# Attention: keys of the biased heads with the other sign, and the sink as a column of the score tiles

### What is the reference?

```python
def _window_gqa_latent(q, k, v, k_ctx, v_ctx, sink):
    ...
    s_loc = jnp.einsum('bnqkgd,bnjkd->bnkgqj', qb, kb).astype(jnp.float32) * scale
    s_loc = jnp.where(mask, s_loc, -jnp.inf)
    s_ctx = jnp.einsum('bnqkgd,bjkd->bnkgqj', qb, k_ctx).astype(jnp.float32) * scale
    sink_col = jnp.broadcast_to(sink.astype(jnp.float32).reshape(1, 1, A_KV_HEADS, G, 1, 1),
                                s_loc.shape[:-1] + (1,))
    p = jax.nn.softmax(jnp.concatenate([s_loc, s_ctx, sink_col], axis=-1), axis=-1)
    ...

def _neighbourhood_latent(q, k, v, k_ctx, v_ctx, rpb):
    ...
    bias = jnp.transpose(rpb[:, jnp.asarray(dr), jnp.asarray(dc)], (1, 0, 2, 3)).astype(jnp.float32)
    s_loc = jnp.einsum('bnqhd,bnjhd->bnhqj', qb, kg).astype(jnp.float32) * scale + bias
    s_loc = jnp.where(jnp.asarray(mask)[:, None], s_loc, -jnp.inf)
    s_ctx = jnp.einsum('bnqhd,bjhd->bnhqj', qb, k_ctx).astype(jnp.float32) * scale
    p = jax.nn.softmax(jnp.concatenate([s_loc, s_ctx], axis=-1), axis=-1)
    ...
```

### What does the change do?

For the four units of keys of the biased heads the 1024 local columns are scaled with the gain of opposite sign (M_KB), and the 256 context columns with the gain as before, by a product of their own. The queries keep their factor of -1/8. Local scores of biased heads so stand in the tile with their own sign, context scores with the other one. The bias is added as loaded, and the factor of `tensor_tensor_reduce` is -1.0 in place of 1.0, so that the tile ends with the same content as before. ScalarE's flip of the bias goes away. For window heads after the first, column 640 of the two score tiles holds the negated sink of the head; ScalarE writes it for the next head at blocks 6 and 7, and blocks of width 640 take the minimum over 641 columns with no separate operation. Blocks 0 and 7 (width 512) and the first head keep the old way.

```diff
--- before.py
+++ after.py
@@ -24,7 +24,7 @@
 V_N2, V_MIX, V_FFN, V_FIN, V_GLN, V_CW, V_CB = 68, 76, 84, 92, 100, 108, 240
 V_N = 288
 
-M_MOD, M_CMOD, M_G1, M_GC, M_QA, M_QB, M_G2, M_RAW = 0, 48, 64, 72, 80, 81, 82, 96
+M_MOD, M_CMOD, M_G1, M_GC, M_QA, M_QB, M_G2, M_KB, M_RAW = 0, 48, 64, 72, 80, 81, 82, 90, 96
 M_N = 144
 
 NPM = 8
@@ -358,7 +358,7 @@
         gated, held_g, kv_made, o_made = signal("gated"), signal("held_g"), signal("kv_made"), signal("o_made")
 
         a_set, a_sq, a_ln, a_rs, a_aff = (signal("a_" + n) for n in ("set", "sq", "ln", "rs", "aff"))
-        a_vv, a_k, a_exp, a_pt, a_out, a_bt = (signal("a_" + n) for n in ("vv", "k", "exp", "pt", "out", "bt"))
+        a_vv, a_k, a_exp, a_pt, a_out, a_col = (signal("a_" + n) for n in ("vv", "k", "exp", "pt", "out", "col"))
         a_sink, a_osq, a_hh, a_act = (signal("a_" + n) for n in ("sink", "osq", "hh", "act"))
         a_gate, a_gd, a_v, a_q, a_o, a_gsq = (signal("a_" + n) for n in ("gate", "gd", "v", "q", "o", "gsq"))
         a_ub, a_tap, a_y = signal("a_ub"), signal("a_tap"), signal("a_y")
@@ -1133,11 +1133,6 @@
                 e.activation(ors[:, o8], ors[:, o8], ACT.Exp, scale=-0.5).then_inc(*a_osq.mark(("r", n)))
 
             for i in range(NI + 4):
-                if i < NI:
-                    n, kind, h, p, b, k0, L = ITEMS[i]
-                    if kind == "b" and b == 0:
-                        e.wait_ge(*l_bias(h))
-                        e.activation(bt[h % 2][:, :], bt[h % 2][:, :], ACT.Copy, scale=-1.0).then_inc(*a_bt.mark(h))
                 if i >= 4:
                     n, kind, h, p, b, k0, L = ITEMS[i - 4]
                     if kind == "a" and b % 4 == 3:
@@ -1161,6 +1156,10 @@
                     e.wait_ge(*d_nm(i))
                     if i >= 3:
                         e.wait_ge(*turned((i - 3, LAST_HALF[i - 3])))
+                    if b >= 6 and n < 7:
+
+                        g = 8 + HEADS[n + 1][1]
+                        e.activation(S[i % 2][:, 640:641], snk[:, g:g + 1], ACT.Copy).then_inc(*a_col.mark((n + 1, i % 2)))
                     e.activation(pp[:, i % 3, 0:w], S[i % 2][:, 0:w], ACT.Exp, bias=nmx[:, c:c + 1], scale=-1.0,
                                  accum_out=den[:, c:c + 1]).then_inc(*a_exp.mark(i))
                     if i == 0:
@@ -1518,7 +1517,8 @@
         def vector_program(e):
             e.wait_ge(*l_const(0))
             e.tensor_scalar(mv[:, M_QA:M_QA + 1], vec[:, V_QA:V_QA + 1], -0.125, None, ALU.mult)
-            e.tensor_scalar(mv[:, M_QB:M_QB + 1], vec[:, V_QB:V_QB + 1], -0.125, None, ALU.mult).then_inc(*d_mv.mark("qg"))
+            e.tensor_scalar(mv[:, M_QB:M_QB + 1], vec[:, V_QB:V_QB + 1], -0.125, None, ALU.mult)
+            e.tensor_scalar(mv[:, M_KB:M_KB + 1], vec[:, V_KB:V_KB + 1], -1.0, None, ALU.mult).then_inc(*d_mv.mark("qg"))
             last = None
             for n in range(16 - NPM):
                 e.wait_ge(*l_row(n))
@@ -1592,6 +1592,10 @@
                     g = mv[:, M_QA:M_QA + 1] if rope else mv[:, M_QB:M_QB + 1]
                 e.wait_ge(*a_rs(u))
                 e.wait_ge(*d_ev(u))
+                if kind == "k" and not rope:
+
+                    e.scalar_tensor_tensor(dst[:, 1024:1280], dst[:, 1024:1280], g, unit_rs(u)[:, 1024:1280], ALU.mult, ALU.mult)
+                    g, w = mv[:, M_KB:M_KB + 1], 1024
                 e.scalar_tensor_tensor(dst[:, 0:w], dst[:, 0:w], g, unit_rs(u)[:, 0:w], ALU.mult, ALU.mult).then_inc(*d_nrm.mark(u))
 
             def unit_rope(u):
@@ -1667,7 +1671,11 @@
                     e.wait_ge(*scored(i))
                     if n >= 4:
                         e.wait_ge(*d_rdn((n - 4, b // 4)))
-                    if kind == "a":
+                    if kind == "a" and w == 640 and n > 0:
+                        if b == 1:
+                            e.wait_ge(*a_col((n, 1)))
+                        e.tensor_reduce(nm, D[:, 0:641], AX, ALU.min).then_inc(*d_nm.mark(i))
+                    elif kind == "a":
                         e.tensor_reduce(nm, D[:, 0:w], AX, ALU.min).then_inc(*d_nm.mark(("r", i)))
                         e.wait_ge(*d_nm(("r", i)))
                         if i == 0:
@@ -1677,8 +1685,8 @@
                         e.tensor_reduce(nm, D[:, 0:256], AX, ALU.min).then_inc(*d_nm.mark(("r", i)))
                         e.wait_ge(*d_nm(("r", i)))
                         if b == 0:
-                            e.wait_ge(*a_bt(h))
-                        e.tensor_tensor_reduce(D[:, 256:w], D[:, 256:w], bt[h % 2][:, B_COL[b]:B_COL[b] + L], 1.0, nm,
+                            e.wait_ge(*l_bias(h))
+                        e.tensor_tensor_reduce(D[:, 256:w], D[:, 256:w], bt[h % 2][:, B_COL[b]:B_COL[b] + L], -1.0, nm,
                                                ALU.add, ALU.min, nm).then_inc(*d_nm.mark(i))
                     if i == 0:
                         e.memset(pp[:, :, 832:896], 0.0).then_inc(*d_set.mark("pad"))
```

### What did one profiled run look like?

How to read it: one execution, slowest core, us unless ns; L and a number is a source line. 1 busy time by engine, 2 the same in 40 slices (tenths; PEclk the granted TensorE clock), 3 DMA queues, 4 the chain that set the end, 5 groups by cost and what they waited for, 6 DMA issues and landing times.

```text
span 2676.4 us, 33078 instructions
## 1 busy us (share of the span) xinstructions
PE 2588.4 (97%) x12550; PEld 2088.0 (78%) x12550; DVE 1483.9 (55%) x1917; ACT 1047.1 (39%) x1709; POOL 1152.7 (43%) x689
## 2 busy tenths in 40 slices
PE   7999999899999999999999999999999999999997
PEld 5778799788777888888887677667877888887885
DVE  5672299898358656655333211123169888876333
ACT  4551467877353332331113441224235444441113
POOL 0233223463466555555454211113475555555452
PEclk8999999999999999999999999999999999999999
DMA  7462101222422232224322111001421222235321
GB/s 285 144 196 62 41 23 22 56 76 68 146 71 87 71 117 80 88 87 167 99 79 103 36 35 40 24 24 32 157 63 55 87 87 87 72 104 195 102 79 63
DMA packets 71581, 235.12 MB, mean 88 GB/s; under 512 B 8945, under 2 KB 11121, under 8 KB 71298
## 3 DMA queue, kind: packets, MB, share of 16 engines
q1 hardware_dynamic: 71426, 233.02, 26.5%
HBM read 179.77 MB, written 39.85 MB: 82 GB/s over the span
## 4 chain that ended last, share of the span: by engine, by line
PE 82%; DVE 10%; ACT 3%; issue 3%; DMA 1%; POOL 0%; SPq 0%; DVEq 0%; ACTq 0%
PE S L863 17%; PE S L463 11%; PE S L464 11%; PE S L841 9%; PE S L845 9%; PE S L842 9%; PE S L697 3%; PE M L713 2%; PE M L948 1%; DVE xt L1795 1%; PE M L466 1%; PE S L681 1%; PE S L682 1%; PE S L963 1%; PE S L482 1%
## 5 line engine op out<-in xcount | busy, mean ns | idle before, releaser
L2177 POOL TENSOR_TENSOR wbl<-rf,wbh 128x512 fp32r<-128x512 f32 (+1 forms) x352 | 514.2, 1467 | 476.1 <-ACT wbh L1257 476.0
L1257 ACT ACTIVATE wbh<-rf 128x512 fp32r<-128x512 f32 (+1 forms) x352 | 215.0, 619 | 689.4 <-PE S L863 360.2
L2054 POOL TENSOR_TENSOR wl<-raw,wh 128x1024 fp32r<-128x1024 f32 x59 | 149.0, 2527 | 571.7 <-ACT wh L1018 571.7
L841 PE MATMUL S<-th_t,wbh 128*128 128x512 f32 x640 | 252.9, 395 | 6.1 <-POOL wbl L2177 3.3
L845 PE MATMUL S<-tl_t,wbh 128*128 128x512 f32 x640 | 252.1, 394 | 0.0
L842 PE MATMUL S<-th_t,wbl 128*128 128x512 f32 x640 | 251.4, 393 | 0.0
L863 PE MATMUL S<-fh,wbh 128*128 128x512 f32 x704 | 221.3, 394 | 2.6 <-DVE xt L1747 2.6
L863 PE MATMUL S<-fl,wbh 128*128 128x512 f32 x704 | 219.9, 392 | 1.2 <-POOL fl L2201 1.2
L863 PE MATMUL S<-fh,wbl 128*128 128x512 f32 x704 | 220.2, 392 | 0.0
L463 PE MATMUL S<-hh,wh 128*128 128x512 f32 (+1 forms) x456 | 193.5, 424 | 10.7 <-DVE gt L1983 3.1
L1745 DVE SCALAR_TENSOR_TENSOR xt<-S,mv,xt 128x1024 f32<-128x1024 f32 (+1 forms) x58 | 72.3, 1247 | 212.4 <-PE S L863 151.7
(11 more groups left out here) (344 smaller groups left out, 5803.9 us busy)
## 6 DMA issues: line engine op xcount, KB each, us to landing
ff<-hid SPq DMA_DIRECT2D x44, 512.0 KB, 6.2
rf<-in_w_d SPq DMA_DIRECT2D x80, 256.0 KB, 2.7
mr<-in_w_modT SPq DMA_DIRECT2D x32, 512.0 KB, 5.1
rf<-in_w_f1g SPq DMA_DIRECT2D x22, 512.0 KB, 3.7
rf<-in_w_f1u SPq DMA_DIRECT2D x22, 512.0 KB, 3.4
hid<-pr SPq DMA_DIRECT2D x22, 512.0 KB, 2.6
rf<-in_w_f2g SPq DMA_DIRECT2D x22, 512.0 KB, 5.1
rf<-in_w_f2u SPq DMA_DIRECT2D x22, 512.0 KB, 3.6
```

The lines of the kernel that those rows point to most:

```text
L841: e.matmul(o, hi[:, k, :], th[part][:, k, :], start=k == 0, stop=False)
L1257: e.activation(flat(wbh[wslot(f, n)][:, :, :])[:, 0:x.shape[1]], x, ACT.Copy).then_inc(*w_hi.mark((f, n)))
L2054: e.tensor_tensor(l, raw[:, w % 3, 0:n], h.bitcast(F), ALU.subtract).then_inc(*w_lo.mark(w))
L2177: e.tensor_tensor(l, x, h.bitcast(F), ALU.subtract).then_inc(*w_lo.mark((f, n)))
```

### How fast was the old version?

| | |
|---|---|
| time, median of 3 runs | 2677.72 us (2676.94 to 2677.79) |
| profiled execution: its own time, its span | 2678.22 us, 2676.4 us |
| busy share of the span: PE, DVE, ACT, POOL | 97%, 55%, 39%, 43% |

### What happened to the run time?

New time over old: 0.9963, so close to no change.

The changed kernel took 2667.71 us (median of 5 runs, 2666.05 to 2669.21), against 2677.79 us (2676.94 to 2681.32) for the kernel before in the same comparison. The ratio is 0.9963, with a 95% interval of 0.9953 to 0.9974: 10.1 us faster, and faster by over 0.2% with all of the interval. The forecast was 2669.4 us.

A forecast was written before the change was run, and what follows sets the result against it. The prediction took a loop of ScalarE's exp, TensorE's transposes and ScalarE's copy-out to pace attention. Its terms, -7.4 - 2 + 2.1 = -7.3 us and about 1 us more for VectorE's slack, gave -8.3: 2669.4 us, range 2661.5 to 2674.

The forecast's parts named there:

- What paces the stage: Attention, 322 to 662 us: exp, transposes, copy-out, next exp set the pace; neither VectorE nor TensorE alone does.
- The flip, forecast at 7.4 us: Biased heads: without ScalarE's sign flip, each head's first item falls from 3.42 to about 2.50 us; 8 x 0.92 saved.
- The minimum with the sink, forecast at 2 us: Window heads: 42 items lose a 215 ns VectorE operation; only ScalarE's waits for it, less one long wait, are credited.
- VectorE's slack: Attention stage: about 1 us more saved because VectorE gains room, taking the sum from -7.3 to -8.3 us.
- The column copies, forecast at 2.1 us: Window heads: 14 one-column ScalarE copies ahead of an exp, partly hidden, add 0.15 us each.
- Nothing for the extra products: Projection: four extra 256-column products for context keys cost nothing, with TensorE 98% busy and VectorE 24%.
- no loss behind the stage: After attention: the later stages are TensorE's, so the gain of 8.3 us should reach the end.
- The feared case: Attention: longer clock dip loses 15 us, copies cost full 225 ns, giving 2685 us; slower by over 0.2%: chance 0.05.

The follow-up runs named there:

- the bias part alone: Kernel before with opposite-sign keys and no flip on ScalarE, sink handled as before: 2671.10 us against 2679.65, ratio 0.9964.
- the sink part alone: Kernel before with the one-column copies and the minimum over 641 columns, bias and flip kept: 2676.71 us against 2679.65, ratio 0.9992.

### Why was the prediction right, and which terms were off?

**The main cause.** The kernel became 10.1 us faster mainly because ScalarE no longer flips the sign of the bias at the beginning of each biased head. With this part of the change alone the kernel took 2671.10 us against 2679.65 for the kernel before in the same comparison, 8.6 us less. In the traces of the kernel before and of the changed one, the eight items with the flip fell from 3.21, 4.03 and six times 3.42 us to 2.31 and 2.50, 7.95 us of the 11.25 by which the attention stage got shorter.

**What paces the stage: right for most items.** The prediction held that a loop does it (exp on ScalarE, transposes on TensorE, copy-out on ScalarE, next exp) and not the total work of one engine. One round of the loop in the changed kernel, on ScalarE and then on TensorE:

```profile
469.27 0.80 ACT L1163 ACTIVATE pp<-S,nmx 128x640 f32<-128x640 f32 x1
...
470.91 0.77 ACT L1152 ACTIVATE pt<-S 128x512 fp32r<-128x512 f32 x2 [0.63 <-PE S L697]
471.56 0.80 ACT L1163 ACTIVATE pp<-S,nmx 128x640 f32<-128x640 f32 x1
```

```profile
470.22 0.77 PE L697 MATMUL S<-cst,pp 128*128 128x128 f32 x5
```

The transposes (L697) start 0.15 us behind the recorded end of the exp (470.07), the copy-out starts at 470.91 and the next exp at 471.56, 2.29 us after the last one. In 116 of the 128 items of the changed kernel, and in 115 before, this distance is 0.13 to 0.16 us, whether TensorE had stood idle or not: the exp lets them go. With VectorE's minimum with the sink, an operation of 0.215 us, put back in 28 of the 42 items that had lost it, 6.0 us of work, the kernel took 2667.61 us, against 2667.71 for the changed kernel, and no interval that ends at one of the 28 grew. VectorE was busy for 46.53 of 50 us in the window heads before, yet 9.0 us less work for it gave 3.06. High busy time of an engine didn't make it the limit there.

Two limits of this. At the other 14 items (blocks 1 and 3, counted from 0, of seven window heads) VectorE's minimum came last before the change, so there VectorE did set the time. And in the biased heads of the changed kernel (540 to 590 us) TensorE was busy for 49.97 of 50 us and VectorE for 49.22, against 48.17 and 47.32 before. No run took work off TensorE, or put work back on VectorE in these heads, so it isn't shown how far each of them is from setting the pace there.

**The flip, forecast at 7.4 us, measured 7.95.** Seven heads lost 0.90 to 0.93 us, as forecast from one of them (0.92). At one head it was 1.53, as ScalarE there had a 0.63 us square for an output norm in its idle time, and nothing was left to hide the flip in:

```profile
502.77 0.63 ACT L1123 ACTIVATE osq<-oa 128x512 f32<-128x512 f32 x1
503.29 0.20 ACT L1123 ACTIVATION_READ_ACCUMULATOR osq<-oa 128x1 f32 x1
503.38 1.43 ACT L1140 ACTIVATE bt<-bt 128x1472 f32<-128x1472 f32 x1
504.70 0.86 ACT L1157 ACTIVATE pt<-S 128x512 fp32r<-128x512 f32 x2
505.80 0.90 ACT L1164 ACTIVATE pp<-S,nmx 128x768 f32<-128x768 f32 x1 [0.24 <-DVE nmx L1681]
```

This is the kernel before; in the changed kernel the same item is the 2.50 us of its neighbours. At the usual head the flip's delay went through to TensorE, whose transposes in the kernel before then stood 0.90 us for the exp:

```profile
600.42 0.88 PE L697 MATMUL S<-cst,pp 128*128 128x128 f32 x6 [0.90 <-ACT pp L1164]
```

The reason given for the flip's price, that it sits in ScalarE's queue ahead of the copy-out, was only part of it: a copy of the same width in the same place that no engine waited for cost 0.56 us in place of 0.92 at six heads, and 4.8 us in place of 7.95 at all eight. The rest, 0.36 us at each of the six and 3.1 in all, came from VectorE's add of the bias, which had to wait for the flip and was then waited for by the exp. The prediction named VectorE's wait but put no price on this order; its number came out because it took the whole interval from the trace.

**The minimum with the sink, forecast at 2 us plus about 1 for VectorE's slack, measured 3.06.** That the sum came out was luck: its first term was too small, and the 1 us had no row behind it. The first term was read from the waits, where ScalarE is said to have waited 3.7 us in 8 times for this minimum, of which one is 1.7. These waits stood at blocks 1 and 3 and fell by 1.7 us. But two intervals of nearly every window head got shorter, from 2.28 to 2.11 us ahead of block 1 and from 2.60 to 2.35 ahead of block 3, and the first of these stood in no wait. In the kernel before, on ScalarE and then on VectorE:

```profile
369.14 0.60 ACT L1157 ACTIVATE pt<-S 128x512 fp32r<-128x512 f32 x1 [0.73 <-PE S L697]
369.80 0.79 ACT L1164 ACTIVATE pp<-S,nmx 128x640 f32<-128x640 f32 x1
```

```profile
369.55 0.22 DVE L1675 TENSOR_SCALAR nmx<-nmx,snk 128x1 f32<-128x1 f32 x1
```

In the changed kernel:

```profile
368.92 0.60 ACT L1152 ACTIVATE pt<-S 128x512 fp32r<-128x512 f32 x1 [0.73 <-PE S L697]
369.41 0.79 ACT L1163 ACTIVATE pp<-S,nmx 128x640 f32<-128x640 f32 x1
```

```profile
368.47 0.82 DVE L1677 TENSOR_REDUCE nmx<-S 128x1 f32<-128x641 f32 x1
```

An exp that waits for nothing starts 0.11 us ahead of the recorded end of the copy-out (368.92 + 0.60 = 369.52, and 369.41); VectorE's minimum had ended at 369.29. Before, the minimum with the sink ended at 369.77, and the exp started at 369.80, 0.06 us behind the copy-out: 0.17 us of waiting for the minimum, with no idle time in the row. The Trainium skill states such an overlap, for ScalarE, in "ScalarE: Activation LUTs", section "What ACT_TABLE_LOAD costs": operations back to back overlap by about 93 ns. The 0.11 us of these rows is near it.

**The column copies, forecast at 2.1 us, measured 1.41.** These are the 14 one-column copies of the sink on ScalarE. The term was mis-sized. It took 0.15 us for each, from the 225 ns record of a 64-column copy; each made its interval longer by 0.10 us (2.29 to 2.38, and 2.46 to 2.57). By the Trainium skill, "ScalarE: Activation LUTs", section "What ACT_TABLE_LOAD costs", a copy with immediate scale and bias takes 186 ns and 0.833 ns for each column, which for one column and less the overlap is an estimate of 94 ns. The traces' 0.10 us agrees with it.

**Nothing for the extra products on VectorE and no loss behind the stage: nothing could be measured.** The forecast placed the four extra products with 256 columns in a stretch in which VectorE is 24% busy. In the changed kernel they ran between 105 and 155 us, 0.48 us each and one 0.89; from 100 to 200 us VectorE was 74% busy before, and TensorE 99%. The step named the wrong stretch, but no price shows. The first exp came 0.11 us later than before, and the stages behind the attention took 0.64 us more. In the six traces taken, of kernels with these products and without, the first exp came between 323.34 and 324.65 us, and the time behind the last exp was 2015.1 to 2016.1 us, so neither difference stands clear of the scatter.

**The sum.** The forecast of 8.3 us less has 1.8 us too little against the measured 10.1. The three terms, flip, minimum and column copies, give 7.95 + 3.06 - 1.41 = 9.6 us in the traces. In the profiled executions 1.48 us more came from a stretch in which TensorE, after 1.70 us of waiting for an exp, ran at a mean granted clock of 0.66 in the kernel before and at 1.00 in the changed one. Whether the change keeps that drop away is open. It was there in the kernel before and with the bias part alone, and absent with the sink part alone, with the whole change, and with the 28 operations put back. With the copy that no engine waits for it was there again (0.78 and 0.88 in two stretches of 5 us), although that kernel's window heads are those of the whole change. All six traces have a second stretch of low clock between 515 and 530 us, and it was not the same in all: with the sink part alone the two intervals around it took 0.95 us more than before. One execution of each was profiled, so the timing of the drop can't be told from chance. The feared case, a longer drop of the clock that makes the kernel slower, did not come.

### What carries over to other kernels?

Where engines pass an item round, price a change by the time from one start of the loop's own operation to the next, item by item, and not by an engine's busy share or by the sum of its waits: records overlap, and here waits of 0.17 us showed in no row. An operation in the loop costs its length less the idle time at just that place, and again what stands in line behind its result; the same 1.43 us cost 0.92 at seven heads and 1.53 at the one where other work had filled the gap. Work removed from an engine that is 93% busy gave a third of its length, because at two thirds of the items the loop through the other engines was the limit, and this engine only at the rest. A price read from the whole interval can be right while the reason given for it is only partly so: here a copy that no engine waits for showed how much of it was the queue and how much the wait for a result.

### What was not expected of the hardware?

A sum of four columns on VectorE, 0.16 us elsewhere, took 1.70 us in the kernel before (and 1.86 in the changed one) beside a long subtraction on GpSimd. VectorE and GpSimd of the kernel before:

```profile
465.78 1.70 DVE L1652 TENSOR_TENSOR den<-den,dsn 128x4 f32<-128x4 f32 x1
467.51 0.18 DVE L1658 RECIPROCAL rdn<-den 128x4 f32<-128x4 f32 x1
```

```profile
464.50 2.95 POOL L2109 TENSOR_TENSOR kl<-kb,kh 64x1280 fp32r<-64x1280 f32 x1
467.52 0.72 POOL L2118 CAST vh<-vv 128x640 fp32r<-128x640 f32 x1
```

It ended at 467.48, just behind GpSimd's operation (467.45), and ScalarE's next exp came 4.13 us after the last one in place of 2.60. The Trainium skill has a rule for it in "SBUF — State Buffer", section "SBUF: two separate sides": VectorE with two inputs from SBUF and a GpSimd operation that reads SBUF share a pair of ports as an exclusive lock, and whichever starts first holds it for the whole operation. The rows agree with it, as GpSimd's operation had started first and both ended within 0.03 us, but no run here moved GpSimd's operation to show that it is the cause. The changed kernel has the same item at 4.05 us; this was no part of the gain.
